# Relative-bias table built in the setup, and column sums of the adaLN units taken in order

**Profile.** One profiled execution on the slowest core, in us unless ns is written; L12 is line 12 of the kernel. 1 busy time (PEld: TensorE's weight loads), 2 busy tenths in 40 slices (PEclk: granted clock), 3 DMA queues, 4 the chain that ended last, 5 costly groups with the idle time before them and its releaser, 6 DMA issues. The chain is left out here.

```text
span 3678.4 us, 54355 instructions
## 1 busy us (share of the span) xinstructions
PE 3383.9 (92%) x20954; PEld 1985.2 (54%) x20954; DVE 2026.2 (55%) x3527; ACT 1247.1 (34%) x2609; POOL 476.4 (13%) x1014
## 2 busy tenths in 40 slices
PE   7888887869899999999988999988798999999998
PEld 3555554536555555555555555665565555555555
DVE  4455655554655554555555555555447555555556
ACT  3345554442322221222235444555323222222221
POOL 1123222221000000000012222222110000000000
PEclk7999998879899999999989999999898999999999
DMA  9233231231223122113123333333521111111111
GB/s 345 75 93 91 74 88 51 69 105 49 85 60 96 59 63 69 58 58 93 55 85 109 116 110 106 123 121 121 179 69 35 46 37 41 46 44 43 40 42 58
DMA packets 247564, 304.14 MB, mean 83 GB/s; under 512 B 24995, under 2 KB 199575, under 8 KB 246754
## 3 DMA queue, kind: packets, MB, share of 16 engines
q1 hardware_dynamic: 217474, 190.70, 16.5%
q0 software_dynamic: 29920, 111.15, 10.0%
HBM read 264.91 MB, written 64.10 MB: 89 GB/s over the span
## 5 line engine op out<-in xcount | busy, mean ns | idle before, releaser
L96 PE MATMUL psum<-h,ffn_high 128*128 128x512 f32 (+1 forms) x2016 | 986.1, 529 | 2.8 <-ACT u L1019 2.8
L98 PE MATMUL psum<-hl,ffn_high 128*128 128x512 bf16 (+1 forms) x2016 | 615.4, 339 | 0.0
L100 PE MATMUL psum<-h,ffn_low 128*128 128x512 bf16 (+1 forms) x2016 | 562.4, 333 | 0.0
L96 PE MATMUL psum<-actr,ffn_high 128*128 128x512 f32 (+1 forms) x960 | 469.4, 529 | 7.3 <-DVE xT L628 7.3
L96 PEld LDWEIGHTS psum<-h,ffn_high 128*128 128x128 f32 x2016 | 390.1, 194 | 88.4 <-issue 8.7
L98 PEld LDWEIGHTS psum<-hl,ffn_high 128*128 128x128 bf16 x2016 | 196.8, 98 | 410.1 <-issue 353.0
L86 PE MATMUL psum<-h,attC_high 128*128 128x384 f32 (+1 forms) x768 | 360.6, 470 | 29.0 <-DMA hl<-act_low_dram 10.2
L1093 DVE TENSOR_SCALAR y<-u,cvT 128x1168 f32<-128x1168 f32 x88 | 78.1, 888 | 542.5 <-ACT u L1024 542.4
L86 PE MATMUL psum<-h,attAB_high 128*128 128x384 f32 (+2 forms) x672 | 328.8, 490 | 13.8 <-DVE attAB_low L189 5.7
L98 PE MATMUL psum<-actl,ffn_high 128*128 128x512 bf16 (+1 forms) x960 | 294.3, 340 | 0.0
L100 PE MATMUL psum<-actr,ffn_low 128*128 128x512 bf16 (+1 forms) x960 | 268.5, 334 | 0.0
(11 more groups left out here) (508 smaller groups left out, 6767.7 us busy)
## 6 DMA issues: line engine op xcount, KB each, us to landing
raws<-in_w_up SPq DMA_DIRECT2D x66, 512.0 KB, 3.9
ada_raw<-in_ada_w SPq DMA_DIRECT2D x24, 1024.0 KB, 9.4
m_raw<-in_ada_w SPq DMA_DIRECT2D x48, 512.0 KB, 6.9
raw_C<-in_cache_c_k POOLq DMA_DIRECT2D x64, 256.0 KB, 4.2
raw_C<-in_cache_c_v POOLq DMA_DIRECT2D x64, 256.0 KB, 3.3
out_ck_s<-in_cache_c_k POOLq DMA_DIRECT2D x8, 1984.0 KB, 8.8
out_cv_s<-in_cache_c_v POOLq DMA_DIRECT2D x8, 1984.0 KB, 14.3
raws<-in_w_in_odd SPq DMA_DIRECT2D x24, 512.0 KB, 5.7
```

The lines of the kernel that those rows point to most:

```text
L96: return pe.matmul(out, w, x[:, lo:hi], start=first and start, stop=last and stop, skip_group_check=True)
L98: return pe.matmul(out, top(w), xl[:, lo:hi], start=first and start, stop=last and stop, skip_group_check=True)
L100: return pe.matmul(out, wl, top(x[:, lo:hi]), start=first and start, stop=last and stop, skip_group_check=True)
```

**Old kernel.**

| | us |
|---|---|
| median of 3 runs | 3684.48 (3679.99 to 3685.9) |
| the profiled execution's own time | 3679.99 |
| its span | 3678.4 |
| TensorE busy | 3383.9 (92%) |
| VectorE busy | 2026.2 (55%) |
| ScalarE busy | 1247.1 (34%) |
| all DMA | 304.14 MB, mean 83 GB/s |

**Task.**

```python
def ada_norm(x, c, w, b, g):
    m = jax.nn.silu(c) @ w + b
    shift, scale, gate = jnp.split(m[:, None, :], 3, axis=-1)
    return rmsnorm(x, g) * (1 + scale) + shift, gate

def relbias_core(q, k, v, table, qpos, kpos, mask):
    s = jnp.einsum('bqhd,bkhd->bhqk', q, k).astype(jnp.float32) * ATTN_SCALE
    rel = jnp.clip(qpos[:, None] - kpos[None, :], -REL_CLIP, REL_CLIP) + REL_CLIP
    s = s + table.astype(jnp.float32)[:, rel][None]
    ...

    for l in range(DEPTH):
        hp, gp = ada_norm(xp, c_prompt, ada_w[l, 0], ada_b[l, 0], norm_g[l, 0])
        ...  # mixer: even_mixer in layer 0, odd_mixer (with relbias_core) in layer 1
        xp = xp + gp * yp
        hp, gp = ada_norm(xp, c_prompt, ada_w[l, 1], ada_b[l, 1], norm_g[l, 1])
        fp, st_p = conv_ffn(hp, zero_state, w_up[l], conv_w[l], conv_b[l], w_down[l])
        xp = xp + gp * fp
```

**Patch.** In the setup TensorE takes the column sums of each unit right after its chunks, where before they were taken one unit later. ScalarE's copies of units 4 and 5 stand after its steps 4 and 6, and those of units 6 to 11 after all eight steps. VectorE's bias additions of units 4 and 5 stand one step earlier. The copy of `rev_dram` to `bias_dram` is issued on SyncE's queue behind chunk 16, and the fill from `neg` behind chunk 21; both are gone from ConvFFN 0, with the waits on them. `neg` is written by GpSimd in the setup.

```diff
--- before.py
+++ after.py
@@ -245,6 +245,7 @@
     lams = sb("lams", [P, 4])
     tab = sb("tab", [16, 257])
     rev = sb("rev", [16, 384])
+    neg = sb("neg", [CHUNK, CHUNK])
     maskf = sb("maskf", [NB, C_N - C_L])
     diag, ts = sb("norm_diag", [P, TOK]), sb("norm_s", [P, KT * TS])
     tmp = [xrow[:, j, :] for j in range(2)]
@@ -275,15 +276,23 @@
             sp.dma_start(raw[c % MOD_RAWS][:, :, :], ada_w[a, c % 2, :, :, 512 * n:512 * (n + 1)]
                          ).then_inc(S.ada_landed[c % MOD_RAWS], 16)
             if c == 11:
-                sp.wait_ge(S.rev_made, 2)
+                sp.wait_ge(S.rev_made, 3)
                 sp.dma_start(G.rev_dram, rev[:, :]).then_inc(S.rev_out, 16)
                 sp.wait_ge(S.small_evac, 1)
                 sp.dma_start(G.whole_dram, whole[:, :, :].rearrange("p k c -> p (k c)")).then_inc(S.small_out, 16)
                 sp.dma_start(G.bias_T_dram, bias_T[:, 48:96]).then_inc(S.small_out, 16)
+            elif c == 16:
+                sp.wait_ge(S.rev_out, 16)
+                sp.dma_start(G.bias_dram, bass.AP(G.rev_dram.tensor, P - 1, [[384, 16], [-1, P], [1, 256]])
+                             ).then_inc(S.rev_out, 16)
+            elif c == 21:
+                sp.wait_ge(S.rev_out, 32)
+                sp.dma_start(G.bias_dram[:, 0:CHUNK, 256 - CHUNK:256].rearrange("h i j -> i h j"),
+                             neg[:, :].unsqueeze(1).broadcast_to([CHUNK, 16, CHUNK])).then_inc(S.rev_out, 16)
         for x in range(2):
             sp.dma_start(rows_by_k(G.raws[x]), first_even(ins, x)).then_inc(S.t_landed[x], 16)
         sp.wait_ge(S.small_out, 32)
-        sp.wait_ge(S.rev_out, 16)
+        sp.wait_ge(S.rev_out, 48)
 
     @block.gpsimd
     def _(pool):
@@ -291,6 +300,7 @@
         pool.memset(G.ones[:, :], 1.0).then_inc(S.set_ones, 1)
         pool.memset(G.eps[:, :], EPS).then_inc(S.set_ones, 1)
         pool.memset(rev[:, 0:P], 0.0).then_inc(S.rev_made, 1)
+        pool.memset(neg[:, :], NEG).then_inc(S.rev_made, 1)
         pool.memset(G.mhalf[:, :], -0.5).then_inc(S.set_ones, 1)
         pool.dma_start(vrow[0:32, :], ins["norm_g"].rearrange("l s (k p) -> (l s k) p", p=P)).then_inc(S.vec_in, 16)
         pool.dma_start(vrow[32:40, :], ins["final_g"].rearrange("(k p) -> k p", p=P)).then_inc(S.vec_in, 16)
@@ -339,11 +349,11 @@
             m_sums(u)
 
         def between(k):
-            if k % 2:
-                m_sums(4 + k // 2)
+            if k in (4, 6):
+                m_sums(4 + (k - 4) // 2)
 
         mod_act(act, S, G, 0, tmp, ts, between)
-        for u in range(8, NU):
+        for u in range(6, NU):
             m_sums(u)
 
     @block.tensor
@@ -372,12 +382,6 @@
                 pe.wait_ge(S.ada_evac, u - 1)
             column_tiles(pe, ps[:, u % 2, :], whole_k, raw[c % MOD_RAWS], 4 * x, x == 0, x == 1
                          ).then_inc(S.ada_used[c % MOD_RAWS], 1)
-
-        def columns(u):
-            pe.wait_ge(S.ada_evac, u + 1)
-            if u >= 2:
-                pe.wait_ge(S.mod_evac, u - 1)
-            column_sums(pe, ps[:, 2 + u % 2, :], m_sum[u % 2], K).then_inc(S.mod_mm, 1)
 
         whole_k = whole[:, :, :].rearrange("p k c -> p (k c)")
         for u in range(NU):
@@ -393,9 +397,10 @@
             if u == 1:
                 pe.wait_ge(S.x_evac, 2 * TB)
                 spread_pe(pe, S, G, 0, diag, rs, rs_s)
-            for v in {3: (2, 3), 4: ()}.get(u, (u - 1,) if u else ()):
-                columns(v)
-        columns(NU - 1)
+            pe.wait_ge(S.ada_evac, u + 1)
+            if u >= 2:
+                pe.wait_ge(S.mod_evac, u - 1)
+            column_sums(pe, ps[:, 2 + u % 2, :], m_sum[u % 2], K).then_inc(S.mod_mm, 1)
 
     @block.vector
     def _(dve):
@@ -461,8 +466,8 @@
         dve.wait_ge(S.mod_evac, 4)
 
         def between(k):
-            if k in (4, 6):
-                modulation(4 + (k - 4) // 2)
+            if k in (3, 5):
+                modulation(4 + (k - 3) // 2)
 
         mod_dve(dve, ch, S, G, 0, tmp, ts, rs, rs_s, between=between)
         for u in range(6, NU):
@@ -683,7 +688,6 @@
         if l == 0:
             m_raw = [sb(f"m_raw{x}_", [P, 4, 512]) for x in range(2)]
             m_sum, whole, bias_T = sb("m_sum", [P, 512]), sb("whole", [P, KT * 32]), sb("bias_T", [P, 48])
-            neg = sb("neg", [CHUNK, CHUNK])
             m_w = ins["ada_w"][1].rearrange("s (h k p) n -> s p h k n", p=P, k=4)
         block = ctx.enter_context(nc.Block())
         w_up = ins["w_up"][l].rearrange("(k p) n -> p k n", p=P)
@@ -766,19 +770,11 @@
                     mod_load(i, 0)
                 if l == 0 and (early or is_last(i)):
                     mod_load(i, 1)
-                if l == 0 and early:
-                    sp.dma_start(G.bias_dram, bass.AP(G.rev_dram.tensor, P - 1, [[384, 16], [-1, P], [1, 256]])
-                                 ).then_inc(S.rev_out, 16)
 
             if l == 0:
                 sp.dma_start(whole[:, :], G.whole_dram).then_inc(S.c_in, 16)
                 sp.dma_start(bias_T[:, :], G.bias_T_dram).then_inc(S.c_in, 16)
             groups(sp, body)
-            if l == 0:
-                sp.wait_ge(S.rev_out, 32)
-                sp.wait_ge(S.rev_made, 3)
-                sp.dma_start(G.bias_dram[:, 0:CHUNK, 256 - CHUNK:256].rearrange("h i j -> i h j"),
-                             neg[:, :].unsqueeze(1).broadcast_to([CHUNK, 16, CHUNK])).then_inc(S.rev_out, 16)
             c = fb + FCH - 4
             for x, i in enumerate((NG - 2, NG - 1)):
                 down(i, c, 0, 0)
@@ -787,7 +783,6 @@
                     mod_load(NG, x)
                 c += 2
             if l == 0:
-                sp.wait_ge(S.rev_out, 48)
                 for x in range(2):
                     j = (AB_CHUNKS + x) % 2
                     c = fb + FCH - 3 + j
@@ -810,7 +805,6 @@
                 pool.dma_start(osample[:, :, bass.ds(2 * i * P, 2 * P)], v[2:18]).then_inc(S.so_out, 16)
 
             if l == 0:
-                pool.memset(neg[:, :], NEG).then_inc(S.rev_made, 1)
                 pool.sem_inc(S.so_free, 1)
             earlier(0)
 
```

**Forecast.** In the first 92 us the layer-0 adaLN weight loads, with full DMA engines, were taken to bound the kernel. 5.5 + 8 + 1 - 0.5 = 14 us over 3684.5 gave 3698 us, range 3689 to 3707.

**Outcome.** The edit cost 0.68% of the run time.

The changed kernel takes 3708.29 us (median of 5 runs, 3703.23 to 3716.26) against 3684.48 us (median of 5, 3679.99 to 3688.72), slower by 23.8 us. The ratio on record is 1.0068, with a 95% interval from 1.0052 to 1.0085, or 19 to 31 us (the two medians by themselves give 1.0065). Over all 22 runs of the changed kernel on record the median is 3709.0 us, from 3703.04 to 3726.07. The profiled execution took 3707.97 us, its span is 3706.4 us.

What follows compares the result with a forecast made beforehand.

Steps and rivals of the forecast that it cites:

- hole in the load queue: Setup: ScalarE's late copy of unit 4 delays chunk 14's load, leaving the queue empty 5 to 6 us; counted as 5.5.
- DRAM copies: Setup: bias copy of 2.1 MB, 5.7 to 7 us, and 0.26 MB fill, about 1.5 us, among the loads; about 8 us.
- TensorE's order: Setup: TensorE slower per unit, with column sums and a copy between units, but overlapping what follows; counted as 1 us.
- What comes back in ConvFFN 0: ConvFFN 0, where the copies came from: TensorE was busy and VectorE full, so 0 to 1 us back; 0.5 subtracted.
- The strongest way to no slowdown: Setup: copies ride where TensorE limits, last column sums save 2 us, the stretch loses only 3 us; 3687.5 us.

**Why the prediction was wrong in size.**

The prediction was right on the direction and on the place: the change lengthens the setup, the one stretch of the kernel where the loads bound the time, and what the setup loses reaches the end, as far as the intervals can tell. It forecast 3698 us with at most 3707, and 3708.29 us was measured, 23.8 us more than the 3684.48 of before. The sum was 14 us: 5.5 for a hole in the load queue, 8 for the DRAM copies, 1 for TensorE's order, less 0.5. The main cause of the measured time is the setup: attention AB starts at 112.88 us and not at 92.09, 20.8 us later. About half of that is a hole in the load queue, the other half two DRAM copies put among the loads; alone they moved the setup's end by 12.0 and 10.7 us. Both terms were too small.

**The hole in the queue: mechanism right, size too small.** The prediction said that ScalarE's copy of unit 4, moved behind its fifth write of `h`, would hold TensorE, that the buffer of chunk 10 would come free too late, and that the queue would be empty for 5 to 6 us. The copy stands at 60.88 us, where 60.96 was forecast; chunk 10 ran at 63.30 us, where 63.5 was forecast; the load into its buffer was issued at 65.30 us, where 65.5 was forecast. But the DMA share is 0.04 from 58 to 60 us and rises only at 66.4 us, so that the queue was empty for 9.1 us from 57.3 us on. The step that failed is the date of the hole's start: the loads were said to be through at about 60.5 us. In the profile before that is when TensorE, which had waited for chunk 13, went on to use it (60.56 us); the bytes were through earlier, in the changed kernel the last ones at about 58.5 us, with the share falling from 57.2 us on. At the other end the first new bytes come at 66.2 us, 0.9 us after the issue at 65.30 us. The Trainium skill, DMA: Bandwidth & Descriptors, section Anatomy of one DMA — SWDGE (gpsimd) path, puts a fixed part of about 2 us on each DMA, most of it the confirmation of the last write (for GpSimd's path; these loads are SyncE's); the 2 us between the last bytes at 58.5 us and 60.56 us agree with it in size, though the two times come from two profiles. With the new order alone, and no copies, the setup ended at 104.07 us, 12.0 us later. With the change whole but ScalarE's copies put back to their old places it ended at 103.60 us, which gives back 9.3 of the 20.8 us: the late copy on ScalarE is shown to be what opens the hole.

**TensorE's order: small, as forecast.** 1 us was counted for TensorE summing each unit before the next. With the DRAM copies moved alone the setup ended at 102.79 us, with the order on TensorE as well at 103.60 us, 0.8 us later. That is no more than the setup's end differs between two profiles of the unedited kernel (92.09 and 92.92 us), so the size is not shown, only that it is small. Two things cancel in it: TensorE is through with the last chunk 2.6 us later (101.30 and not 98.75 us), but has only one unit's column sums behind it and not two, and at the full clock (1.06 us against 3.59).

**The DRAM copies: too cheap.** The prediction counted 8 us, from 2.1 MB at the 297 to 369 GB/s that the queue reached in ConvFFN 0 while the bias copy ran, and 1.5 us for the fill, for which it gave no working. Moved alone, both cost 10.7 us, of which the bias copy had 9.8 and the fill 0.9. The rates that were used are those of a mix: in those 10 us of ConvFFN 0 3.3 MB were moved, of which the copy is at most 2.1, so that other transfers kept the figure up. With the bias copy alone in the setup, the queue moved 326 GB/s around it and not the 387 of the loads, which makes 6.7 us; 1.6 us are the last column sums at the lower clock (3.59 us where the profile before has 1.95, as in a second profile of the unedited kernel); the remaining 1.5 us stand behind the copy, where TensorE had waited 10.57 us for the chunk queued after it, and were not traced further. From 80 to 84 us of the changed kernel, within the 17.2 us from its issue to its landing, the queue shows a full share and only 251 to 273 GB/s, against 387 for the loads. The Trainium skill, Perfetto Trace Analysis, section DMA Optimizations, says that DMAs under 2 KB have significant overhead per transfer; the trace fits that if it holds for each piece, since the pieces are 1 KB here and 2 KB in the loads (326 against 387 GB/s), but no run here kept the bytes and changed only the pieces.

**What comes back in ConvFFN 0: right.** 0 to 1 us was counted, and ConvFFN 0 went from 905.8 to 904.6 us in the two profiles; over all eight profiles, with the copies moved or not, it lies between 904.6 and 906.3 us with no order.

**The strongest way to no slowdown did not come.** It had the copies ride in time in which TensorE is the limit. Of 12.0 us for the order and 10.7 us for the copies, made one at a time, the change has 20.8 instead of 22.7. At most 1.9 us are hidden, and that is about what the setup's end varies by with the clock.

**Left out of the sum.** The two profiles differ by 28 us and not by 20.8. Attention C is 17.1 us longer and attention AB 8.1 us shorter, with no change in either. In attention C TensorE's granted clock falls to its lower level, 1.2 GHz, for about 13 us at one place of an iteration; the changed kernel's profile has four such dips and that of before none. The unedited kernel profiled again had three of them and took 942.4 us in attention C instead of 928.0. So the unedited kernel makes this draw too, and no effect of the change is needed for it; that the change leaves its odds alone is not shown, with one profile of the changed kernel. It also sets how far single times can be trusted: 13 runs of the unedited kernel on one chip went from 3674.16 to 3696.06 us. A range of 18 us around a forecast of a setup loss left little room for that spread: the setup's 20.8 us alone would give 3705.3 us, inside the range, so that it was missed by the two terms and the draw together.

**What to carry to other kernels.**

Where loads go round a few buffers, the queue runs dry as soon as one consumer is held longer than the loads in flight last, and a copy moved on a third engine can do that: follow it from that engine to the release of the buffer. Date the end of the queue by the DMA share in short stretches, not by when the waiting engine goes on: here that put a hole of 9.1 us at 5.5. Price a DRAM-to-DRAM copy in small pieces by the time it adds where the queue is full, not by the rate of a window that it shares with large loads; and leave it where TensorE is the limit, since there it cost nothing that could be seen. A difference of 1 or 2 us between two single profiles is not a result while the clock of a few matmuls can make it.

**What the runs showed that was not expected.**

The granted clock of TensorE drops at a fixed place of a loop in some iterations only: 0 dips of about 13 us in one profile of a program and 3 in the next of the same program, worth 14.4 us in attention C. In stretches of 1 us a dip reads 0.50 (in the second profile of the unedited kernel from 2204 to 2217 us) and the clock around it reads 1.00, the two levels of 1.2 and 2.4 GHz; the Trainium skill, TensorE: Matmul & The Clock Gate, Part 1: The HAM clock gate (the "warmup" mystery), says that the gate's recorded ratio is one half or full and never between, and the trace agrees. What decides whether an iteration has a dip was not found. That dip came right behind 4 us in which TensorE was busy for 1.84, and one of the changed kernel's behind 4 us with 1.83; but the first profile of the unedited kernel has 4 us with 1.87, from 2199 to 2203 us, and no dip. The same happens in the setup: its last 16 column sums took 1.95 us in one profile and 3.59 in the next.

A DRAM copy of 2.1 MB put among loads that bound the time moved the end by 9.8 us, of which 1.6 are the clock's, where loads of the same size take 5.4 us at 387 GB/s.
